# One block of keys per attention step, with four one-bank score buffers and five probability tiles

**Profile.** How to read it: one execution, slowest core, us unless ns; L and a number is a source line. 1 busy time by engine, 2 the same in 40 slices (tenths; PEclk the granted TensorE clock), 3 DMA queues, 4 the chain that set the end, 5 groups by cost and what they waited for, 6 DMA issues and landing times. The chain is left out here.

```text
span 3607.8 us, 75985 instructions; the slowest of 8 cores (3588.9 to 3607.8 us)
## 1 busy us (share of the span) xinstructions
PE 2859.1 (79%) x26151; PEld 1817.1 (50%) x26151; DVE 1624.2 (45%) x3842; ACT 2388.9 (66%) x3399; POOL 623.5 (17%) x830
## 2 busy tenths in 40 slices
PE   3577676777728788787777878768999999999998
PEld 1234333333315555555555555535666666666665
DVE  1466665666632131222111110316666666666665
ACT  0677787777738787878897878864455545554554
POOL 0122323223210000000111000001222222222222
PEclk8798888988959999989999989989999999999999
DMA  8212212121043223132424110310110011001100
GB/s 250 91 60 74 80 53 75 59 71 60 30 88 79 40 73 67 47 65 89 99 65 117 34 32 31 113 47 22 51 48 33 33 51 48 33 33 51 48 13 24
DMA packets 154577, 223.62 MB, mean 62 GB/s; under 512 B 11232, under 2 KB 118368, under 8 KB 152864
## 3 DMA queue, kind: packets, MB, share of 16 engines
q1 hardware_dynamic: 149856, 210.32, 20.1%
q0 software_dynamic: 4352, 8.46, 0.9%
HBM read 166.18 MB, written 52.58 MB: 61 GB/s over the span
## 5 line engine op out<-in xcount | busy, mean ns | idle before, releaser
L1191 ACT ACTIVATE PP<-SB 128x1024 bf16<-128x1024 f32 x1104 | 1095.5, 1011 | 227.6 <-PE SB L1139 100.5
L1528 ACT ACTIVATE ACC<-PU,FCB,FCW 128x256 f32<-128x256 f32 x704 | 395.4, 564 | 567.0 <-PE PU L1437 565.2
L1437 PE MATMUL PU<-HT,WUP 128*128 128x258 bf16 x5632 | 731.4, 274 | 47.3 <-DVE ACC L1610 39.1
L1437 PEld LDWEIGHTS PU<-HT,WUP 128*128 128x128 bf16 x5632 | 533.8, 98 | 260.3 <-issue 114.3
L1133 PE MATMUL SB<-HEAD 96*128 96x256 bf16 x4096 | 657.2, 281 | 4.5 <-issue 4.5
L1165 PE MATMUL OB<-HEAD,PP 128*128 128x65 bf16 x8576 | 458.9, 197 | 222.6 <-ACT PP L1191 214.1
L1165 PEld LDWEIGHTS OB<-HEAD,PP 128*128 128x128 bf16 x8576 | 360.0, 99 | 436.3 <-issue 433.0
L1605 DVE SCALAR_TENSOR_TENSOR ACC<-PU,FCW,ACC 128x256 f32<-128x256 f32 x704 | 336.8, 483 | 401.2 <-ACT ACC L1528 400.8
L1216 DVE RECIPROCAL RD<-OB 128x2 f32<-128x2 f32 x128 | 21.8, 171 | 965.1 <-PE OB L1165 860.7
L1680 POOL TENSOR_TENSOR ACTT<-ACC 128x256 bf16<-128x256 f32 x352 | 256.1, 727 | 903.2 <-ACT ACC L1532 900.8
L1133 PEld LDWEIGHTS SB<-HEAD 96*128 96x128 bf16 x4096 | 335.3, 100 | 40.2 <-issue 5.0
(11 more groups left out here) (197 smaller groups left out, 3229.2 us busy)
## 6 DMA issues: line engine op xcount, KB each, us to landing
X<-xs SPq DMA_DIRECT2D x16, 2048.0 KB, 9.6
STG<-w_up SPq DMA_DIRECT2D x22, 1024.0 KB, 5.9
STG<-w_ada SPq DMA_DIRECT2D x16, 1024.0 KB, 8.8
XD<-xs SPq DMA_DIRECT2D x16, 1024.0 KB, 5.0
out<-XD SPq DMA_DIRECT2D x16, 1024.0 KB, 4.9
STG<-w_down SPq DMA_DIRECT2D x11, 1024.0 KB, 5.0
WIS<-w_in SPq DMA_DIRECT2D x8, 1280.0 KB, 13.3
WAS<-w_ada SPq DMA_DIRECT2D x4, 2048.0 KB, 11.3
```

The source lines that it names most:

```text
L1191: e.activation(out=PP[n % 2][:, 0:w], in_=SB[n % 2][:, 0:w], func=AF.Exp, scale=0.125).then_inc(p_ok, 1)
L1437: ins = e.matmul(PU[n % 3][:, 0:258], lhsT=WUP[:, kc, lo:lo + 128], rhs=HT3[q % 2][:, kc, :], start=kc == 0, stop=kc == 7)
L1528: e.activation(out=ACC[k % 3][:, half, :], in_=PU[n % 3][:, 0:256], func=AF.Identity, scale=FCW[:, mm, 0:1], bias=FCB[:, mm:mm + 1]).then_ ...
```

**Old kernel.**

| what | value |
|---|---|
| time, median of 3 runs | 3615.8 us |
| the profiled execution | 3609.3 us; span of the slowest core 3607.8 us |
| attention stage on that core (start of the first to start of the last exponential) | 1073.5 to 2395.7 us |
| PE busy, whole span | 2859.1 us (79%) |
| ACT busy, whole span | 2388.9 us (66%) |
| exponentials of attention | 1104, 1095.5 us busy, 227.6 us idle ahead of them |

**Reference program.**

```
SEQ = 8192; ATTN_HEADS = 8; HEAD_DIM = 64; MOBA_BLOCK = 256; MOBA_TOPK = 3

def moba_attention(q, k, v):
    ...
    gate = jnp.einsum('bhsd,bhnd->bhsn', q.astype(jnp.float32), k_mean)
    ...
    top_v, top_i = lax.top_k(gate, n_sel)
    ...
        s = jnp.einsum('bhqd,bhqnkd->bhqnk', qc, kg).astype(jnp.float32) * scale
        ...
        mask = valid[..., None] & (k_pos <= q_pos[:, None, None])
        s = jnp.where(mask, s, -jnp.inf)
        p = jax.nn.softmax(s.reshape(B, H, Q_CHUNK, -1), axis=-1).reshape(s.shape)
        return jnp.einsum('bhqnk,bhqnkd->bhqd', p.astype(vg.dtype), vg)

def reference(...):
    ...
        attn = moba_attention(q, k, v)
        xr = causal_dwconv(xr, lru_conv_w[l], lru_conv_b[l])
        lru = rg_lru(...) * jax.nn.gelu(gr)
        mix = jnp.concatenate([rmsnorm(lru, lru_out_g[l]), rmsnorm(attn, attn_out_g[l])], axis=-1)
        x = x + g1 * (mix @ w_out[l])
        h2 = rmsnorm(x, norm2_g[l]) * (1.0 + sc2) + sh2
        up = causal_dwconv(h2 @ w_up[l], ffn_conv_w[l], ffn_conv_b[l])
        gate, val = jnp.split(up, 2, axis=-1)
        x = x + g2 * ((jax.nn.silu(gate) * val) @ w_down[l])
```

**Modification.** A step becomes one block of keys (256 keys by 256 queries, 512 score columns, one bank). There are four score buffers of one bank and five probability tiles of 512 columns, and PE runs `qk` three steps ahead of `pv`. The number of steps goes from 8 x 138 to 8 x 276. Matmuls and their shapes stay; the own block's exponential is 384 columns wide, all others 512. The tables FCW and FCB of the third stage are allocated and loaded there. The diff, cut:

```
-            PP = [sb("PP%d" % i, [128, 1024], BF16) for i in range(2)]
+            PP = [sb("PP%d" % i, [128, 512], BF16) for i in range(5)]
...
-            SB = [ps("SB%d" % i, [128, 1024]) for i in range(2)]
+            SB = [ps("SB%d" % i, [128, 512]) for i in range(4)]
...
-                    for jp in range(i + 1):
-                        steps.append((h, i, jp))
+                    for j in range(2 * i + 2):
+                        steps.append((h, i, j))
...
-                        if n >= 2:
-                            e.wait_ge(p_ok, n - 1)
-                        s = SB[n % 2]
+                        if n >= 4:
+                            e.wait_ge(p_ok, n - 3)
+                        s = SB[n % 4]
...
+                            if j <= 2 * i:
+                                e.matmul(s[:, 0:256], lhsT=KX[hb][0:96, ka], rhs=QX[hb][0:96, qc], start=True, stop=True)
+                                ins = e.matmul(s[:, 256:512], lhsT=KX[hb][0:96, kb], rhs=QX[hb][0:96, qc], start=True, stop=True)
+                            else:
+                                e.matmul(s[:, 0:256], lhsT=KX[hb][0:64, ka], rhs=QX[hb][0:64, qc], start=True, stop=False)
+                                e.matmul(s[:, 0:128], lhsT=IDB[:], rhs=TRI[:], start=False, stop=True)
+                                e.matmul(s[:, 256:384], lhsT=KX[hb][0:64, kb], rhs=QX[hb][0:64, i * 256 + 128:(i + 1) * 256], start=True, stop=False)
+                                ins = e.matmul(s[:, 256:384], lhsT=IDB[:], rhs=TRI[:], start=False, stop=True)
...
-                    qk(0)
+                    for n in range(3):
+                        qk(n)
                     for n in range(total):
-                        if n + 1 < total:
-                            qk(n + 1)
+                        if n + 3 < total:
+                            qk(n + 3)
                         pv(n)
...
-                        if n >= 2:
-                            e.wait_ge(pv_ok, n - 1)
-                        w = 896 if jp == i else 1024
-                        e.activation(out=PP[n % 2][:, 0:w], in_=SB[n % 2][:, 0:w], func=AF.Exp, scale=0.125).then_inc(p_ok, 1)
+                        if n >= 5:
+                            e.wait_ge(pv_ok, n - 4)
+                        w = 384 if j == 2 * i + 1 else 512
+                        e.activation(out=PP[n % 5][:, 0:w], in_=SB[n % 4][:, 0:w], func=AF.Exp, scale=0.125).then_inc(p_ok, 1)
...
+            FCW = sb("FCW", [128, 44, 3]); FCB = sb("FCB", [128, 44])
...
+                    e.dma_start(out=FCW[:], in_=fcw).then_inc(fc_in, 16)
+                    e.dma_start(out=FCB[:], in_=fcb).then_inc(fc_in, 16)
```

More of the change, by code:

```diff
@@ L106, in build @@
         FLG = sbT("FLG", [128, 1])
-        FCW = sbT("FCW", [128, 44, 3]); FCB = sbT("FCB", [128, 44])
         CT = sbT("CT", [128, 8]); N2G = sbT("N2G", [128, 8]); MIXG = sbT("MIXG", [128, 8])
@@ L139, in build @@
                       (CW, cw), (CB, cb), (GQ, gq), (GK, gk), (FLG, flag), (PBT, pastb),
-                      (TRI, tri), (MKH, mkh), (FCW, fcw), (FCB, fcb), (N2G, n2g), (MIXG, mixg))
+                      (TRI, tri), (MKH, mkh), (N2G, n2g), (MIXG, mixg))
             const_in = sem("const_in")
@@ L1017, in build @@
             for h in range(8):
-                for g in range(2):
+                for g in range(4):
                     steps.append((h, -1, g))
@@ L1111, in qk @@
                     def qk(n):
-                        h, i, jp = steps[n]
+                        h, i, j = steps[n]
                         hb = h % 2
@@ L1115, in qk @@
                             e.wait_ge(hd_in[hb], 64 * (h // 2 + 1))
-                        if n >= 2:
-                            e.wait_ge(p_ok, n - 1)
-                        s = SB[n % 2]
+                        if n >= 4:
+                            e.wait_ge(p_ok, n - 3)
+                        s = SB[n % 4]
                         if i < 0:
-                            for tt in range(32):
-                                tile = jp * 32 + tt
+                            for tt in range(16):
+                                tile = j * 16 + tt
                                 dst = s[:, tt * 32:(tt + 1) * 32]
@@ L1129, in qk @@
                             qc = slice(i * 256, (i + 1) * 256)
[L1130 to L1139, removed]
+                            ka = slice(j * 256, j * 256 + 128)
+                            kb = slice(j * 256 + 128, j * 256 + 256)
+                            if j <= 2 * i:
[6 more added lines that the diff above has]
+                                ins = e.matmul(s[:, 256:384], lhsT=IDB[:], rhs=TRI[:], start=False, stop=True)
                         ins.then_inc(s_ok, 1)
                     def pv(n):
-                        h, i, jp = steps[n]
+                        h, i, j = steps[n]
                         o = h * (NP + 1) + i + 1
@@ L1147, in pv @@
                         e.wait_ge(p_ok, n + 1)
-                        if jp == 0 and o >= 2:
+                        if j == 0 and o >= 2:
                             e.wait_ge(ao_ok, o - 1)
                         if i < 0:
-                            for tt in range(32):
-                                ins = e.matmul(ob[0:NH, 0, 0:65], lhsT=PP[n % 2][:, tt * 32:(tt + 1) * 32], rhs=vx[:, jp * 32 + tt, :],
-                                               start=jp == 0 and tt == 0, stop=jp == 1 and tt == 31)
-                        else:
-                            if jp == 0:
+                            for tt in range(16):
+                                ins = e.matmul(ob[0:NH, 0, 0:65], lhsT=PP[n % 5][:, tt * 32:(tt + 1) * 32], rhs=vx[:, j * 16 + tt, :],
+                                               start=j == 0 and tt == 0, stop=j == 3 and tt == 15)
+                        else:
+                            own = j == 2 * i + 1
+                            if j == 0:
@@ L1157, in pv @@
                                 e.matmul(OBF[o % 2][:, 0:130], lhsT=ZB[:], rhs=KX[h % 2][:, 0:130], start=True, stop=False)
-                            for tt in range(4):
+                            for kh in range(2):
                                 for qh in range(2):
[L1160 to L1166, removed]
+                                    if own and kh == 1 and qh == 0:
+                                        continue
+                                    col = 256 if own and kh == 1 else kh * 256 + qh * 128
+                                    ins = e.matmul(ob[:, qh, 0:65], lhsT=PP[n % 5][:, col:col + 128], rhs=vx[:, j * 2 + kh, :],
+                                                   start=False, stop=own and kh == 1)
@@ L1330, in build @@
             at_in = sem("at_in"); lr_in = sem("lr_in")
+            fc_in = sem("fc_in")
             hl_in = sem("hl_in")
@@ L1548, in _ @@
                     e.activation(out=HNH, in_=XH, func=AF.Copy, scale=ST3[0:NH, 7:8]).then_inc(hx_ok, 1)
+                    e.wait_ge(fc_in, 32)
                     for q in range(NP):
```

**Predicted.** The prediction took ACT's exponentials to bound the attention stage: 207 us added less 145 us of waits made some 60 us of loss, taken as 45 us. It forecast 3660 us, 3615 to 3715 with 8 chances in 10.

**Effect.** New time over old: 0.9517, so faster.

The change made the kernel faster: the ratio to the kernel before is 0.9517, with a 95% interval of 0.9496 to 0.9539. The four times have a median of 3493.07 us (3436.75 to 3574.58); two of them were disturbed by a lower clock on a die and are left out of the ratio, and the other two are 3436.75 and 3438.28 us. The prediction, 3660 us in a range of 3615 to 3715, was wrong in its direction and its range.

What follows compares the result with a forecast made beforehand.

Steps and rivals of the forecast that it cites:

- a fixed part paid in full by each exponential: Attention stage, ACT: each exponential costs about 168 ns beside 0.836 ns a column, so the smaller ones total 1302 us.
- the term of 207 us: Attention stage, ACT: time added by 2080 exponentials of 512 columns and 128 of 384, 207 us more than before.
- strongest way to the other side: Attention stage: fixed part not adding up back to back, or about 100 ns; kernel near 3520 us; faster by over 2% 0.05.
- the waits for scores go: Attention stage, ACT: three steps of lead remove most waits for scores, giving back about 145 us.
- that half: Half of the ordinary steps' 88.0 us of waits, expected to stay because PE is too slow at lower clock.
- set the pace at 1.024 us a step: Steady part of attention: PE needs about 0.85 us per step, then waits for ACT, at 1.024 us for 1024 columns.
- The 36.0 us that the prediction left for the start and the changes of head: Attention stage, ACT: waits at the start and at changes of head, 36.0 us, expected to stay.
- its three waits: ACT's waits in the attention stage: masked last step 100.5 us, ordinary steps 88.0 us, start and changes of head 36.0 us.
- PE sets nothing: Attention stage: PE has room, with 0.85 us of work against 1.19 us of ACT per two blocks.
- the third stage does not change: Third stage: no change expected from the smaller steps and deeper queue.

**Why the prediction was wrong.**

**The main cause.** ACT sets the pace of the attention stage, and the deeper queue of scores (four buffers with PE three steps ahead, instead of two with PE one step ahead) both ended most of its waits (227.6 us of idle time ahead of the exponentials became 62.7 us) and let each exponential start before the one ahead had ended. That overlap, about 0.11 us an instruction, kept the busy time at 1088.5 us (1095.5 us before) although the number of exponentials doubled. So the stage went from 1323.1 to 1151.2 us, and the kernel to 0.9517 of its time (0.9496 to 0.9539).

**The step that failed: a fixed part paid in full by each exponential.** The prediction took 896 columns in 917 ns and 1024 in 1024 ns, worked out 596 ns for 512 columns and 489 ns for 384, and added them up to 1302 us, a loss of 207 us on ACT. The durations were right: 0.60 and 0.49 us for exponentials that follow a wait. Adding them up was wrong. In the changed kernel 512 columns come every 0.49 us, and the busy time is 1088.5 us: the term of 207 us came out as a gain of 7.0. When the changed kernel was run with a wait of each exponential for the end of the one before, the sum came true, 1306.8 us, and with the hand-over of 0.09 us each the kernel took 3835.6 us. So 218.3 us of the sum were overlap; with them the net of the change turns from 46.4 us of loss (1306.8 + 62.7 - 1323.1) to 171.9 us of gain.

**The trace of before showed the overlap, but in few places.** The group of its exponentials in the page before, and a line of ACT's timeline (start, duration, engine, line, shape of the first, count, wait ahead):

```profile
L1191 ACT ACTIVATE PP<-SB 128x1024 bf16<-128x1024 f32 x1104 | 1095.5, 1011 | 227.6 <-PE SB L1139 100.5
```

```profile
2048.72 1.83 ACT L1191 ACTIVATE PP<-SB 128x896 bf16<-128x896 f32 x2 [0.61 <-PE SB L1139]
```

The 1104 exponentials would be 1116 us at their mean of 1.011 us, one behind the other, and are busy for 1095.5 us, so some 20 us overlapped: in the records of the trace, 221 of them start before the one ahead has ended. The line of the timeline is such a place. Two exponentials of 896 and 1024 columns, 0.917 and 1.024 us alone, take 1.83 us together and not 1.94. At the others the scores of the next step came just at or after the end of the one in work, and a duration that is seen only behind a wait is the cost of one instruction alone. It bounds the cost in a full queue from above and does not tell it; the few pairs did. The prediction took the durations alone.

It named the outcome as its strongest way to the other side, a fixed part that does not add up when exponentials stand back to back, with a kernel near 3520 us, but gave faster by over 2% a chance of only 0.05. The measurement went that way, and further, since the fixed part left in the queue is about 0.487 - 512 x 0.000836 = 0.06 us and not the 0.1 us assumed there.

The Trainium skill, "ScalarE: Activation LUTs", section "What ACT_TABLE_LOAD costs", gives an activation with immediate operands 186 ns beside 0.833 ns a column, and says that activations back to back overlap by about 93 ns. This trace agrees with both within some 20 ns: 168 ns beside 0.836 ns a column, and 0.11 us of overlap.

**What was right: the waits for scores go.** The prediction had 145 us of idle time come back: nearly all of the masked steps' 100.5 us and half of the ordinary steps' 88.0 us. It was 164.9 us. The masked steps went to 13.1 us and the ordinary ones to 42.3 us, 133.1 us in all. Of the 42.3 us, 34.2 fall where the clock records of the trace have PE at 1.2 GHz, as the prediction had it for that half. Most of what is left of the 164.9 us comes from waits that it did not count. The groups of ACT before by shape show them (busy us, mean ns, idle ahead and its causes):

```profile
L1191 ACT ACTIVATE PP<-SB 128x1024 bf16<-128x1024 f32 x976 | 986.8, 1023 | 126.3 <-PE SB L1133 88.0 <-PE SB L1127 5.3 <-issue 1.2
...
L1191 ACT ACT_TABLE_LOAD x1 | 1.3, 1283 | 30.7 <-PE SB L1127 30.7
```

Of the 126.3 us only 94.5 have a cause named; the rest are gaps too short for that, 490 in the records of the trace, 31.8 us in all. They became 4.2 us. So in the steady part ACT did not quite set the pace at 1.024 us a step, as the prediction had it: a step took 1.05 or 1.12 us. The 36.0 us that the prediction left for the start and the changes of head (line 1127) were mostly no part of the stage, since 30.7 us of them stand ahead of the table load. That its three waits, 224.5 us together, come so near the stage's 227.6 us is chance.

**Also right: PE sets nothing and the third stage does not change.** The prediction gave PE 0.85 us of work for two blocks. In the changed kernel its busy time is 1114 of 1152 us, but that is no proof of a limit: with the wide step and three score buffers the same matmuls of the attention fit in a stage of 1100.6 us. ACT takes 0.98 us for two blocks in a queue. The third stage stayed as it was: the attention stage's 171.9 us are, within a microsecond, the whole difference of the spans (172.6 us).

**The smaller step is not what pays.** With the wide 1024-column step kept and only a third score buffer and a second step of lead (and 16 short sums of the modulation left out, 13.3 us of PE time), the kernel took 3392.65 us, ratio 0.9365 (0.9273 to 0.9457): queued exponentials came every 0.916 us, two blocks each, against 0.98 us for two small ones. Halving the step costs some 70 us of ACT time (1088.5 against 1017.9 us); the four one-bank buffers are one way to get the depth, and not the cheapest for ACT. They fit beside the sum of the modulation, though, and the third wide buffer took its bank. The opposite corner, small steps with two buffers and PE one step ahead, took 4265.74 us, with 1304.5 us of busy time and 667.8 us of idle time; but the granted clock was 0.52 through that stage, so its idle time does not measure the depth alone. What that corner takes at the higher clock stays open.

**What to carry to other kernels.**

Where the engine that sets the pace handles one input at a time, read from the rows whether its instructions ever stand in a queue: compare the busy time with count times mean duration, and look at the few pairs that do stand back to back for what they save. If most never overlap, a deeper queue can gain twice, by the waits and by the fixed part of each instruction, and the fixed part must not be multiplied by the new count. Buy that depth with the largest step that still fits, since the part that does not overlap is paid per instruction.

**What the runs showed of the hardware.**

Queued exponentials overlap by the same 0.11 us at both widths: 1.024 us alone against 0.916 us in the queue for 1024 columns, 0.598 against 0.49 us for 512. The Trainium skill, "Perfetto Trace Analysis", section "Optimizing Scalar/DVE Operations", says that about half of a profiled instruction's latency beside its columns, the acknowledgement of the write, overlaps with the next instruction; here it was 0.11 of 0.17 us. No run here shows which part of the instruction it is.

A wait of ACT for its own last instruction costs 0.09 us beyond the lost overlap (seven such exponentials of 0.598 us take 4.74 us).

PE's clock did not come back in the run with small steps and no depth. Windows of the same 50 us early in the stage, of the kernel before, the changed kernel and that run, in this order, and that run's third stage (us, then busy time and count of PE, PEld, DVE, ACT, POOL, granted clock, DMA share, GB/s):

```profile
1120.00:1170.00 50.00, 39.30 (x540) 26.64 (x540) 12.01 (x42) 42.80 (x44) 2.90 (x4) 1.00 0.29 69
```

```profile
1120.00:1170.00 50.00, 49.75 (x632) 29.73 (x630) 16.65 (x56) 50.00 (x104) 3.62 (x5) 1.00 0.21 65
```

```profile
1120.00:1170.00 50.00, 44.48 (x346) 22.16 (x345) 11.94 (x42) 32.87 (x56) 2.89 (x4) 0.53 0.13 35
3050.00:4260.00 1210.00, 1126.08 (x7967) 743.77 (x7967) 769.67 (x1747) 603.18 (x1209) 259.81 (x369) 0.98 0.12 39
```

In all three PE was nearly idle from 1000 to 1070 us (11.9 to 16.4 us busy) at a clock of 0.55 to 0.60. Two were at 2.4 GHz by 1120 us; the third stayed almost wholly at 1.2 GHz until the third stage (0.52 from 1078 to 3050 us, 0.98 from 3050 us on). What kept it down was not tested.
